# Token gathering of a two-layer mixture-of-experts block: one stage of eight matmul groups, or a first part ahead of the experts and three parts inside them

## The chip, the cores and the metric

One core of a Trainium2 chip runs the whole program. The metric is the device time of one execution in microseconds, from the first to the last instruction and what lies around them; the median of several executions is compared.

## The reference, cut to what matters

Two layers, each an attention mixer and a mixture of 32 experts over 256 tokens of width 1024 in float32. The change is in the second half of each layer.

```python
def grouped_moe(h, w_router, w_gate, w_up, w_down):
    ...
    xb = jnp.concatenate([hf, jnp.zeros((1, D), hf.dtype)], axis=0)[buf_tok]
    xb = xb.reshape(n_blocks, MOE_BLOCK, D)
    def expert_block(args):
        xblk, e = args
        return (jax.nn.silu(xblk @ w_gate[e]) * (xblk @ w_up[e])) @ w_down[e]
    ...
    out = jnp.zeros((T + 1, D), h.dtype).at[buf_tok].add(yb * buf_w[:, None].astype(h.dtype))
```

Every token goes to two experts. The 512 pairs of a token and an expert are sorted by expert, each expert takes its rows, and the results go back to the tokens with their weights.

## The kernel before, in words

The layers run one after the other. In each, the mixer (normalisation, projections, 16 heads, output projection) is followed by a second normalisation, the router and the experts. A sorted list of 512 slots holds the token and expert pairs; expert e reads a window of W = 64 slots from its start. The starts are computed on the chip and lie in a small integer table.

**Gathering.** `route` on TensorE (lines 1440 to 1495) computes router scores, transposes h to token-major form (`h2`), counts and prefix-sums the selection (CNT, POS, START), issues WARM[3] = 14 transposes that feed nothing (`keep_clock`, line 1262), and then gathers: for each of the 8 chunks of 128 channels, two accumulating matmuls (line 1494) multiply a 128x128 tile of `h2` by the 128x512 selection matrix `sel_s` (512 slots). A float32 matmul is two passes on the engine, each with its own weight load, so the stage is 32 passes of 512 columns. ScalarE (line 835) copies the even chunks from PSUM to `xs`, VectorE (line 1200) the odd ones. VectorE builds `sel_s` before (lines 1124 to 1127) and the table after it (lines 1129 to 1137, semaphore `s_tab`). GpSimd copies the first 64 slots of each chunk to `xblk` for expert 0 (lines 652 to 655), and for each later expert reads the start from the table and copies its window (`tokens`, line 664), two experts ahead through two buffers.

**Experts.** `expert(e)` on TensorE (lines 1549 to 1570): gate and up (`gate_up`, line 1501, 16 matmuls each), combine of expert e-2 (line 1534), down of expert e-1 (line 1522), transposes of the hidden rows (lines 1510 and 1512). Bank DOWN of PSUM takes the result of down, and VectorE copies it out (`result`, line 1159, `s_yc`). ScalarE does tanh (line 840) and the copy of the transposed hidden rows (line 844); VectorE does the rest of the activation (lines 1151 and 1153). The first 8 experts (`HEAD`) are written out, then a loop of 4 rounds runs 6 each, then two calls finish.

**Weights.** Each expert has three blocks of 2 MB: gate, up, down. The SyncE queue loads them in order of use into 9 buffers (`stream_expert`, line 562, and the loop at line 627). The order is gate 0, up 0, gate 1, up 1, down 0, gate 2, up 2, down 1, and so on, 96 per layer; the load at place q waits until TensorE has used the block at place q-9. After the last expert block the queue goes on with the weights of the next layer.

**Overflow.** If some expert has more than 64 tokens, a second path redoes the layer in a loop over 32 experts, each with NBLK = 4 blocks written out one after the other. Every engine reads the largest count from the table after its experts and jumps over this path; on TensorE the read is at line 1580 and the path ends at line 1605. It is not taken here. After the jump comes the normalisation of the next layer (`norm`, lines 1264 to 1280), whose matmuls (line 1270) use squares that ScalarE makes (line 723) of the x that VectorE has updated (line 1229).

Of the kernel before, what the change touches and what calls it, by code (L numbers as in the profile page):

```python
# [13 lines left out]
P = 128  # L14
D = 1024
T = 256
# [177 lines left out]
def psum_groups():  # L194
# [3 lines left out]
    for l in range(DEPTH):  # L198
# [28 lines left out]
        g += [("XS", l, c) for c in range(DC)]  # L227
# [31 lines left out]
def build(nc, x, c, w_ada, b_ada, g_mix, w_in, qn_a, kn_a, qn_b, kn_b, w_pa, w_pb, w_out, g_ffn,  # L259
# [7 lines left out]
    with ctx:  # L267
# [148 lines left out]
        s_xsa = sem("xs_even_ready")  # L416
        s_xsv = sem("xs_odd_ready")
# [22 lines left out]
        def released(g):  # L440
# [41 lines left out]
            if k == "XS":  # L482
                return [(XC[r[1] % 2], 4 * l + r[1] // 2 + 1)]
# [160 lines left out]
        def _(pool):  # L644
            pool.memset(wr_sb[:, DC:DC + 3, :], 0.0).then_inc(s_wz, 1)

            for l in range(DEPTH):
# [4 lines left out]
                for cc in range(DC):  # L652
                    pool.wait_ge(XC[cc % 2], 4 * l + cc // 2 + 1)
                    ins = pool.tensor_copy(xblk[:, 0, cc, :], xs[:, cc, 0:W])
                ins.then_inc(s_xb, 1)
# [3 lines left out]
                def tokens(e, j, first_use):  # L659
                    if not first_use:  # L660
                        pool.wait_ge(s_ud, e + (NE * l - 1))
                    first = pool.value_load(tables[l][0:1, e:e + 1] if isinstance(e, int) else tables[l][0:1, bass.ds(e, 1)],
                                            min_val=0, max_val=SLOTS)
                    pool.tensor_copy(xblk[:, j], xs[:, :, bass.ds(first, W)]).then_inc(s_xb, 1)  # L664

                tokens(1, 1, True)
# [22 lines left out]
        def _(act):  # L689
# [100 lines left out]
            for l in range(DEPTH):  # L790
# [41 lines left out]
                for cc in range(0, DC, 2):  # L832
                    g = ("XS", l, cc)
                    full_wait(act, g)
                    act.activation(xs[:, cc, 0:SLOTS], ps(g)[:, :], ACT.Copy).then_inc(s_xsa, 1)
# [9 lines left out]

                def step(e, j):

                    n = e + NE * l
                    tanh_gate(n, j, s_ud, s_th)
                    hidden_T(n, j, s_hd, s_hx)  # L850
# [27 lines left out]
        def _(dve):  # L878
# [188 lines left out]
            def route(l):  # L1067
# [56 lines left out]
                for t in range(TT):  # L1124
                    link(dve.tensor_scalar(sel_t[:, t], iota, rt[:, 5, t:t + 1], None, ALU.is_equal))
                    dve.scalar_tensor_tensor(sel_s[:, t], iota, rt[:, 6, t:t + 1], sel_t[:, t],
                                             ALU.is_equal, ALU.add).then_inc(s_S, 1)
# [10 lines left out]

                oh = lambda r, t: rt[:, r, t * NE:(t + 1) * NE]
# [31 lines left out]
            for l in range(DEPTH):  # L1171
# [25 lines left out]
                for cc in range(1, DC, 2):  # L1197
                    g = ("XS", l, cc)
                    full_wait(dve, g)
                    dve.tensor_copy(xs[:, cc, 0:SLOTS], ps(g)[:, :]).then_inc(s_xsv, 1)  # L1200
# [38 lines left out]
        def _(pe):  # L1239
# [194 lines left out]
            def route(l):  # L1434
# [51 lines left out]
                for cc in range(DC):  # L1486
                    g = ("XS", l, cc)
                    begin(g)
                    if cc == 0:
                        pe.wait_ge(s_h2, 4 * l + 4)  # L1490
                    for t in range(TT):
                        if cc == 0:
                            pe.wait_ge(s_S, TT * l + t + 1)
                        ins = pe.matmul(ps(g)[:, :], h2[:, t, cc, :], sel_s[:, t], start=(t == 0), stop=(t == TT - 1))  # L1494
                    full_inc(ins, g)
# [43 lines left out]
            def experts(l):  # L1539
# [8 lines left out]
                def expert(e, i):  # L1548
# [5 lines left out]
                    if e < NE:  # L1554
                        pe.wait_ge(s_xb, n + 1)
                        for g in range(2):
                            gate_up(g, weights(("wg", "wu")[g], e, more), bank[GU + j], xblk[:, j], (s_gd, s_ud)[g])
# [7 lines left out]
                    if 1 <= e <= NE:  # L1565
                        pe.wait_ge(s_hx, n)
                        down(weights("wd", e - 1, more), 1 - j, s_yd)
# [4 lines left out]

                for e in range(HEAD):
# [6 lines left out]
                count = pe.value_load(tables[l][0:1, NBLK * NE:NBLK * NE + 1], min_val=0, max_val=T)  # L1580
# [99 lines left out]
```

## Time and profile before

| | us |
|---|---|
| median of 3 runs | 1478.73 (1476.99 to 1483.6) |
| profiled execution, its own time | 1480.32 |
| its span, first to last instruction | 1478.6 |
| TensorE busy (matmul) | 1419.9 (96%) |
| VectorE, ScalarE, GpSimd busy | 411.0, 229.9, 43.8 |
| DMA, mean over the span | 345 GB/s |
| DMA while the experts run | 427 GB/s |

The page splits the span in 40 slices of 37 us; the experts of layer 0 lie from 304 to 749 us, those of layer 1 from 1024 to 1469 us. Busy shares say which engine worked, not which one the others waited for: both TensorE and the DMA are near full while the experts run, so the order of releases has to be read. Lines are those of the kernel before; PE is a matmul pass, PEld its weight load, which overlaps the pass before; SPq is the queue of SyncE that issues the loads. Matmuls are pipelined, so a pass is shown longer than the distance from one to the next.

### The profile page before, as it was taken

What the parts mean: (1) busy time and instruction counts of PE and PEld (TensorE: products, weight loads), DVE (VectorE), ACT (ScalarE), POOL (GpSimd) and SP (SyncE); (2) the same over time, 40 slices, a digit from 0 to 9 for tenths busy, and PEclk for the clock granted to TensorE, in tenths of its full rate; (3) what the DMA queues carried; (4) which work ended last, traced back from release to release, by engine and by line L of the source; (5) the groups of instructions that cost most, each with busy time, mean ns of one, the idle gap of its engine ahead of it and who ended that gap; (6) DMA issues with size and microseconds to landing.
All of it is one profiled execution on the core that took longest, in us unless ns stands there. A gap on an engine that the chain in (4) does not pass through costs nothing.

```text
span 1478.6 us, 21790 instructions
## 1 busy us (share of the span) xinstructions
PE 1419.9 (96%) x9104; PEld 873.1 (59%) x9104; DVE 411.0 (28%) x1175; ACT 229.9 (16%) x478; POOL 43.8 (3%) x86
## 2 busy tenths in 40 slices
PE   6999999999999999999989999999999999999997
PEld 4446779855555555554455477896555555555453
DVE  1485522511111111111137742223111111111112
ACT  1234520200000000000023343011000000000000
POOL 0000000000000000000000000000000000000000
PEclk9999999999999999999999999999999999999999
DMA  9956886169999999999997655731999999999994
GB/s 370 382 218 271 311 345 245 58 260 428 426 427 426 428 429 428 430 428 429 423 350 278 233 218 189 277 114 60 429 427 426 428 428 428 430 427 430 427 429 204
DMA packets 62594, 509.85 MB, mean 345 GB/s; under 512 B 7872, under 2 KB 10688, under 8 KB 31808
## 3 DMA queue, kind: packets, MB, share of 16 engines
q1 hardware_dynamic: 60496, 507.83, 83.3%
q10 hardware_dynamic: 2032, 1.10, 0.2%
q8 instruction: 47, 0.77, 0.2%
q14 instruction: 19, 0.16, 0.0%
HBM read 507.81 MB, written 1.05 MB: 344 GB/s over the span
## 4 chain that ended last, share of the span: by engine, by line
PE 77%; DMA 17%; DVE 4%; ACT 1%; issue 1%; DVEq 0%; SPq 0%; ACTq 0%; POOLq 0%; POOL 0%
PE bank L1501 25%; DMA extra<-in_w_up_dram 16%; PE bank L1522 11%; PE bank L1317 7%; PE bank L1390 7%; PE bank L1534 6%; PE bank L1425 4%; PE bank L1406 4%; PE bank L1494 2%; PE bank L1262 2%; PE bank L1355 1%; PE bank L1270 1%; PE bank L1510 1%; PE bank L1373 1%; PE bank L1294 1%; PE bank L1344 1%
## 5 line engine op out<-in xcount | busy, mean ns | idle before, releaser
L1501 PE MATMUL bank<-ring,hT 128*64 128x256 f32 x3392 | 400.6, 390 | 13.4 <-DMA ring<-in_w_up_dram 10.7
L1501 PEld LDWEIGHTS bank<-ring,hT 128*64 128x64 f32 x3392 | 235.8, 134 | 160.5 <-DMA ring<-in_w_up_dram 16.5
L1151 DVE SCALAR_TENSOR_TENSOR work<-work,bank 128x256 f32<-128x256 f32 x64 | 26.9, 420 | 482.0 <-ACT work L840 482.0
L1522 PE MATMUL bank<-ring,work 128*64 128x512 f32 x672 | 153.4, 598 | 0.0
L1534 PE MATMUL bank<-work,hT 64*128 64x256 f32 x1024 | 127.9, 389 | 2.0 <-DVE hT L1159 2.0
L1317 PE MATMUL bank<-ring,hT 128*128 128x512 f32 (+1 forms) x320 | 128.3, 561 | 1.3 <-ACT hT L730 1.3
L1390 PE MATMUL bank<-hT,ring 128*128 128x256 f32 x512 | 117.7, 384 | 0.0
L1159 DVE COPY hT<-bank 128x512 f32<-128x512 f32 x64 | 44.2, 691 | 258.0 <-PE bank L1522 258.0
L1534 PEld LDWEIGHTS bank<-work,hT 64*128 64x128 f32 x1024 | 93.6, 186 | 37.1 <-issue 24.3
L1390 PEld LDWEIGHTS bank<-hT,ring 128*128 128x128 f32 x512 | 96.0, 192 | 12.7 <-issue 0.7
L1317 PEld LDWEIGHTS bank<-ring,hT 128*128 128x128 f32 x320 | 61.2, 193 | 66.4 <-issue 62.3
L1522 PEld LDWEIGHTS bank<-ring,work 128*64 128x64 f32 x672 | 44.5, 136 | 85.9 <-issue 85.9
L844 ACT ACTIVATE work<-bank 128x512 f32<-128x512 f32 x64 | 38.2, 598 | 365.2 <-PE bank L1512 365.2
L840 ACT ACTIVATE work<-bank 128x256 f32<-128x256 f32 x64 | 24.6, 384 | 449.3 <-PE bank L1501 449.3
L1501 PE MATMUL bank<-extra,hT 128*64 128x256 f32 x704 | 83.8, 388 | 5.8 <-DMA extra<-in_w_up_dram 5.8
L1522 PE MATMUL bank<-extra,work 128*64 128x512 f32 x352 | 80.4, 598 | 1.4 <-ACT work L844 1.4
L1501 PEld LDWEIGHTS bank<-extra,hT 128*64 128x64 f32 x704 | 50.0, 134 | 36.9 <-DMA extra<-in_w_up_dram 8.6
L1425 PE MATMUL bank<-work,ring 128*128 128x256 f32 x256 | 61.5, 402 | 0.0
L1425 PEld LDWEIGHTS bank<-work,ring 128*128 128x128 f32 x256 | 61.3, 336 | 0.1
L664 POOL COPY hT<-work 128x512 f32 x62 | 38.4, 620 | 765.0 <-PE bank L1501 737.6
L1406 PE MATMUL bank<-work,ring 128*128 128x256 f32 x256 | 56.5, 380 | 0.0
L919 DVE SCALAR_TENSOR_TENSOR ring<-ring,cond 128x2048 f32<-128x2048 f32 x20 | 46.8, 2350 | 25.2 <-ACT ring L713 25.2
(173 smaller groups left out, 996.1 us busy)
## 6 DMA issues: line engine op xcount, KB each, us to landing
ring<-in_w_gate_dram SPq DMA_DIRECT2D x64, 2048.0 KB, 27.1
ring<-in_w_up_dram SPq DMA_DIRECT2D x42, 2048.0 KB, 27.9
ring<-in_w_down_dram SPq DMA_DIRECT2D x42, 2048.0 KB, 29.6
ring<-in_w_ada_dram SPq DMA_DIRECT2D x24, 2048.0 KB, 12.5
extra<-in_w_up_dram SPq DMA_DIRECT2D x22, 2048.0 KB, 29.1
extra<-in_w_down_dram SPq DMA_DIRECT2D x22, 2048.0 KB, 28.5
ring<-in_w_in_dram SPq DMA_DIRECT2D x16, 2048.0 KB, 12.0
ring<-in_w_out_dram SPq DMA_DIRECT2D x4, 2048.0 KB, 13.5
```

The source lines that it names most:

```text
L664: pool.tensor_copy(xblk[:, j], xs[:, :, bass.ds(first, W)]).then_inc(s_xb, 1)
L844: act.activation(hx[:, j], bank[HID][:, :], ACT.Copy).then_inc(s_ready, 1)
L919: dve.scalar_tensor_tensor(wt[:, 0, :], wt[:, 1, :], cond[:, 2 * cp + 1:2 * cp + 2], wt[:, 0, :], ALU.mult, ALU.add).then_inc(s_asum, 1)
L1159: dve.tensor_copy(yb[:, j].rearrange("p (j q) -> p j q", j=4), bank[DOWN][:, :].rearrange("p (q j) -> p j q", j=4)).then_inc(s_copied, 1)
L1262: pe.transpose(bank[NBANK - 1][:, 0:P], ident, ident)
L1317: ins = pe.matmul(ps(g)[:, 0:n], hT[:, cc, t * P:(t + 1) * P], wt[:, cc, :], start=(cc == 0), stop=(cc == DC - 1))
L1390: ins = pe.matmul(ps(g)[:, (m % 2) * T:(m % 2 + 1) * T], wt[:, cc, (m % 4) * P:(m % 4 + 1) * P], hT[:, cc, :], start=(cc == 0), stop=(cc = ...
L1406: ins = pe.matmul(ps(g)[:, u * T:(u + 1) * T], wt[:, k, m * P:(m + 1) * P], yT[:, br, k, :], start=(k == 0), stop=(k == 3))
L1425: ins = pe.matmul(ps(g)[:, u * T:(u + 1) * T], wt[:, k, cc:D:DC], gth[:, 0, 4 * half + k, :], start=(half == 0 and u == 0 and k == 0), sto ...
L1501: ins = pe.matmul(dst[64 * half:64 * half + 64, g * 256:g * 256 + 256], xb[:, cc, :], wv[:, cc, :, half, :], start=(cc == 0 and g == 0), s ...
L1522: ins = pe.matmul(bank[DOWN][64 * out_half:64 * out_half + 64, :], hx[:, j, v * P + 64 * half:v * P + 64 * half + 64], wv[:, m, :, out_hal ...
L1534: ins = pe.matmul(bank[ACC + cc // 2][:, (cc % 2) * T:(cc % 2 + 1) * T], yb[rows, j, k * P:(k + 1) * P], hx[rows, j, 2 * P:2 * P + T], sta ...
```

## The change

- The gather is split into four parts of 128 slots. Part 0 stays ahead of the experts: 16 matmuls of 128 columns in two groups (channels 0 to 3 and 4 to 7), copied out by ScalarE and VectorE. Parts 1 to 3 are done in halves within experts 0 to 5, between gate and up, 8 matmuls of 128 columns each, into bank DOWN; ScalarE copies each half to `xs` (`tokens_out`).
- The selection matrix is built for columns 0 to 127, then the table, then for columns 128 to 511.
- Expert 0 reads `xs` directly; GpSimd's eight copies for it are gone, and GpSimd waits for the parts before experts 2, 4 and 6.
- New waits on TensorE: on the copy of part 0 before expert 0, on `s_Sl` and `s_xsp` before a gather in an expert and before down, and the wait for `s_yc` ahead of the gather in experts 2 to 5, where it was ahead of combine.
- TensorE reads the largest count before the experts, not after them, and the four blocks of its overflow path are an inner loop.

```diff
         g += [("MS", l, 1), ("RB", l, 1)]
         g += [("RT", l)] + [("H2", l, q) for q in range(4)]
         g += [("CNT", l), ("POS", l), ("START", l)]
-        g += [("XS", l, c) for c in range(DC)]
+        g += [("XS", l, c) for c in range(2)]
         g += [("MOE", l)]
     g += [("FIN", q) for q in range(4)]
     return g
...
                 pool.memset(xs[:, :, SLOTS:SPAD], 0.0).then_inc(s_pad, 1)
                 pool.wait_ge(s_pad, l + 1)
-                for cc in range(DC):
-                    pool.wait_ge(XC[cc % 2], 4 * l + cc // 2 + 1)
-                    ins = pool.tensor_copy(xblk[:, 0, cc, :], xs[:, cc, 0:W])
-                ins.then_inc(s_xb, 1)
                 pool.wait_ge(s_tab, l + 1)
                 def tokens(e, j, first_use):
                     if not first_use:
                         pool.wait_ge(s_ud, e + (NE * l - 1))
+                    if isinstance(e, int) and e in (2, 4, 6):
+                        pool.wait_ge(s_xsp, 6 * l + e)
                     first = pool.value_load(tables[l][0:1, e:e + 1] if isinstance(e, int) else tables[l][0:1, bass.ds(e, 1)],
                                             min_val=0, max_val=SLOTS)
                     pool.tensor_copy(xblk[:, j], xs[:, :, bass.ds(first, W)]).then_inc(s_xb, 1)
+                for s in XC:
+                    pool.wait_ge(s, l + 1)
                 tokens(1, 1, True)
                 def step(e, j):
...
                     full_wait(act, g)
                     act.activation(h2[:, q // 2, 4 * (q % 2):4 * (q % 2) + 4, :],
                                    ps(g)[:, :].rearrange("p (c n) -> p c n", c=4), ACT.Copy).then_inc(s_h2, 1)
-                for cc in range(0, DC, 2):
-                    g = ("XS", l, cc)
-                    full_wait(act, g)
-                    act.activation(xs[:, cc, 0:SLOTS], ps(g)[:, :], ACT.Copy).then_inc(s_xsa, 1)
+                g = ("XS", l, 0)
+                full_wait(act, g)
+                act.activation(xs[:, 0:4, 0:P], ps(g)[:, :].rearrange("p (c s) -> p c s", c=4), ACT.Copy).then_inc(s_xsa, 1)
                 act.wait_ge(s_tab, l + 1)
                 def tanh_gate(e, j, s_done, s_tanh):
...
                     act.wait_ge(s_done, e + 1)
                     act.activation(hx[:, j], bank[HID][:, :], ACT.Copy).then_inc(s_ready, 1)
+                def tokens_out(n):
+                    part, half = 1 + n // 2, n % 2
+                    act.wait_ge(s_xsg, 6 * l + n + 1)
+                    act.activation(xs[:, 4 * half:4 * half + 4, part * P:(part + 1) * P],
+                                   bank[DOWN][:, :].rearrange("p (c s) -> p c s", c=4), ACT.Copy).then_inc(s_xsp, 1)
+
                 def step(e, j):
                     n = e + NE * l
+                    if isinstance(e, int) and e < 6 and e != 1:
+                        tokens_out(e)
                     tanh_gate(n, j, s_ud, s_th)
+                    if isinstance(e, int) and e == 0:
+                        tokens_out(1)
                     hidden_T(n, j, s_hd, s_hx)
                 for e in range(HEAD):
...
                 dve.tensor_reduce(rt[:, 5, 0:TT], p2(4), AX.X, ALU.add)
                 link(dve.tensor_reduce(rt[:, 6, 0:TT], p2(7), AX.X, ALU.add))
-                for t in range(TT):
-                    link(dve.tensor_scalar(sel_t[:, t], iota, rt[:, 5, t:t + 1], None, ALU.is_equal))
-                    dve.scalar_tensor_tensor(sel_s[:, t], iota, rt[:, 6, t:t + 1], sel_t[:, t],
-                                             ALU.is_equal, ALU.add).then_inc(s_S, 1)
+                def gather_matrix(cols, s_ready):
+                    for t in range(TT):
+                        ins = dve.tensor_scalar(sel_t[:, t, cols], iota[:, cols], rt[:, 5, t:t + 1], None, ALU.is_equal)
+                    link(ins)
+                    for t in range(TT):
+                        ins = dve.scalar_tensor_tensor(sel_s[:, t, cols], iota[:, cols], rt[:, 6, t:t + 1], sel_t[:, t, cols],
+                                                       ALU.is_equal, ALU.add)
+                    ins.then_inc(s_ready, 1)
+
+                gather_matrix(slice(0, P), s_S)
                 full_wait(dve, ("START", l))
                 st = ps(("START", l))
...
                                             ALU.add, ALU.min)
                 ins.then_inc(s_tab, 1)
+                gather_matrix(slice(P, SLOTS), s_Sl)
                 oh = lambda r, t: rt[:, r, t * NE:(t + 1) * NE]
                 dve.tensor_copy(rt[:, RANK, :], ps(("POS", l))[:, TT * NE:2 * TT * NE]).then_inc(s_slot, 1)
                 for t in range(TT):
...
                 route(l)
                 for b in BATCHES[l][2:]:
                     take_mod(b)
-                for cc in range(1, DC, 2):
-                    g = ("XS", l, cc)
-                    full_wait(dve, g)
-                    dve.tensor_copy(xs[:, cc, 0:SLOTS], ps(g)[:, :]).then_inc(s_xsv, 1)
+                g = ("XS", l, 1)
+                full_wait(dve, g)
+                dve.tensor_copy(xs[:, 4:8, 0:P], ps(g)[:, :].rearrange("p (c s) -> p c s", c=4)).then_inc(s_xsv, 1)
                 n = NE * l
                 dve.wait_ge(s_Wm, l + 1)
                 for e in range(2):
...
                 ins = pe.matmul(ps(g)[:, 0:NE], ccol[:, :], upper[0:NE, 0:NE], start=True, stop=True)
                 full_inc(ins, g)
                 keep_clock(l, WARM[3])
-                for cc in range(DC):
-                    g = ("XS", l, cc)
+                pe.wait_ge(s_h2, 4 * l + 4)
+                pe.wait_ge(s_S, l + 1)
+                for half in range(2):
+                    g = ("XS", l, half)
                     begin(g)
-                    if cc == 0:
-                        pe.wait_ge(s_h2, 4 * l + 4)
+                    full_inc(gather(ps(g), 0, half), g)
+
+            def gather(dst, part, half):
+
+                for k in range(4):
                     for t in range(TT):
-                        if cc == 0:
-                            pe.wait_ge(s_S, TT * l + t + 1)
-                        ins = pe.matmul(ps(g)[:, :], h2[:, t, cc, :], sel_s[:, t], start=(t == 0), stop=(t == TT - 1))
-                    full_inc(ins, g)
+                        ins = pe.matmul(dst[:, k * P:(k + 1) * P], h2[:, t, 4 * half + k, :],
+                                        sel_s[:, t, part * P:(part + 1) * P], start=(t == 0), stop=(t == TT - 1))
+                return ins
+
             def gate_up(g, wt, dst, xb, s):
                 wv = wt.rearrange("p (c n u v) -> p c n u v", c=DC, u=2, v=2)
...
                     more, later = (0, 0) if i is None else (i * 32, i * UNROLL)
                     n = later + (e + NE * l)
                     if e < NE:
-                        pe.wait_ge(s_xb, n + 1)
-                        for g in range(2):
-                            gate_up(g, weights(("wg", "wu")[g], e, more), bank[GU + j], xblk[:, j], (s_gd, s_ud)[g])
+                        if e:
+                            pe.wait_ge(s_xb, n - l)
+                            xb = xblk[:, j]
+                        else:
+                            for s in XC:
+                                pe.wait_ge(s, l + 1)
+                            xb = xs[:, :, 0:W]
+                        gate_up(0, weights("wg", e, more), bank[GU + j], xb, s_gd)
+                        if e < 6:
+                            if e == 0:
+                                pe.wait_ge(s_Sl, l + 1)
+                            if e == 1:
+                                pe.wait_ge(s_xsp, 6 * l + 1)
+                            if e >= 2:
+                                pe.wait_ge(s_yc, n - 1)
+                            gather(bank[DOWN], 1 + e // 2, e % 2).then_inc(s_xsg, 1)
+                        gate_up(1, weights("wu", e, more), bank[GU + j], xb, s_ud)
                     if e == 1:
                         pe.wait_ge(s_hb, n)
                         pe.wait_ge(s_swe, n)
...
                         combine(j, s_cb, e == 2, False)
                     if 1 <= e <= NE:
                         pe.wait_ge(s_hx, n)
+                        if e < 6:
+                            pe.wait_ge(s_xsp, 6 * l + e + 1)
                         down(weights("wd", e - 1, more), 1 - j, s_yd)
                     if 1 <= e < NE:
                         pe.wait_ge(s_hb, n + 1)
                         pe.wait_ge(s_swe, n + 1)
                         hidden_T(j, s_hd)
+                pe.wait_ge(s_tab, l + 1)
+                count = pe.value_load(tables[l][0:1, NBLK * NE:NBLK * NE + 1], min_val=0, max_val=T)
                 for e in range(HEAD):
                     expert(e, None)
                 with pe.Fori(0, ROUNDS) as i:
...
                         expert(HEAD + j, i)
                 for e in (NE, NE + 1):
                     expert(e, None)
-                count = pe.value_load(tables[l][0:1, NBLK * NE:NBLK * NE + 1], min_val=0, max_val=T)
                 with pe.If(count > overflow_at):
                     f = fb[l]
...
                     pe.sem_inc(f["down"], 1)
                     pe.sem_inc(f["up"], 1)
                     with pe.Fori(0, NE) as e:
-                        pe.wait_ge(f["landed"], e * 48 + 48)
-                        for b in range(NBLK):
+                        with pe.Fori(0, NBLK) as b:
                             n = e * NBLK + (b + 1)
+                            pe.wait_ge(f["landed"], e * 48 + 48)
                             pe.wait_ge(f["x"], n)
                             gate_up(0, ring[:, 0, :], bank[GU], xblk[:, 0], None)
                             gate_up(1, ring[:, 1, :], bank[GU], xblk[:, 0], f["up"])
```

## Rows read from the trace of the kernel before

**Rows 1.** The page: share of each engine, and its slices (DMA):

```profile
PE 1419.9 (96%) x9104; PEld 873.1 (59%) x9104; DVE 411.0 (28%) x1175; ACT 229.9 (16%) x478; POOL 43.8 (3%) x86
...
DMA  9956886169999999999997655731999999999994
```

**Rows 2.** Chain in time, layer 0: start, duration, what, passes:

```profile
602.32 39.64 DMA extra<-in_w_up_dram
...
686.06 3.87 PE bank L1501 x32
...
730.10 3.85 PE bank L1501 x32
```

**Rows 3.** Timeline of SyncE: start, duration, the load issued, while experts run:

```profile
308.52 0.33 SPq L562 DMA_DIRECT2D ring<-in_w_up_dram  x1
...
378.33 0.33 SPq L627 DMA_DIRECT2D ring<-in_w_down_dram  x1
...
391.83 0.33 SPq L627 DMA_DIRECT2D ring<-in_w_down_dram  x1
```

**Rows 4.** Windows: length, busy us (instructions) PE, PEld, DVE, ACT, POOL; clock, DMA:

```profile
300.00:306.00 6.00, 4.67 (x20) 2.23 (x20) 2.33 (x6) 0.60 (x1) 1.38 (x4) 1.00 0.00 0
360.00:480.00 120.00, 120.00 (x892) 65.18 (x890) 19.85 (x45) 8.45 (x17) 5.56 (x9) 1.00 1.01 427
286.00:289.00 3.00, 3.00 (x14) 2.94 (x15) 2.83 (x9) 0.00 (x0) 0.00 (x0) 0.50 0.00 0
```

**Rows 5.** Timeline of TensorE around the gather; in brackets idle time and releaser:

```profile
304.64 11.10 PE L1501 MATMUL bank<-ring,hT 128*64 128x256 f32 x96 [1.33 <-POOL hT L654]
...
1024.35 11.10 PE L1501 MATMUL bank<-ring,hT 128*64 128x256 f32 x96 [1.36 <-POOL hT L654]
```

**Rows 6.** Chain in time around the gather: passes of 512 and of 128 columns:

```profile
289.58 12.03 PE bank L1494 x28
...
262.88 3.57 PE bank L1270 x32
...
273.40 3.04 PE bank L1447 x24
...
951.91 30.57 PE bank L1425 x128
```

**Rows 7.** Timeline of VectorE in the gather: matrix, table, last copy, slot weights:

```profile
287.91 0.75 DVE L1126 SCALAR_TENSOR_TENSOR work<-con,work 128x512 f32<-128x512 f32 x1
...
290.59 0.17 DVE L939 SCALAR_TENSOR_TENSOR mscale<-mod,g_sb 128x8 f32<-128x8 f32 x1
...
303.35 0.69 DVE L1200 COPY work<-bank 128x512 f32<-128x512 f32 x1 [2.74 <-PE bank L1494]
```

**Rows 8.** Loads issued at line 562: us from issue to landing:

```profile
DMA to landing us min/median/max: 7.3/13.1/40.7
```

**Rows 9.** TensorE from layer 0 to layer 1: timeline, and its sequencer at line 1580:

```profile
746.64 2.00 PE L1534 MATMUL bank<-work,hT 64*128 64x256 f32 x16 [0.80 <-DVE hT L1159]
753.73 5.34 PE L1270 MATMUL bank<-con,hT 128*128 128x128 f32 x32 [5.10 <-issue]
...
L1580 PEldq SEQ_ASSERT  x2: 26/26/27, 747.5 to 1467.2; - x2
```

**Rows 10.** Same stretch: ScalarE's timeline, and a window of TensorE at the lower clock:

```profile
749.20 3.16 ACT L723 ACTIVATE hT<-xT 128x256 f32<-128x256 f32 x8 [8.51 <-DVE xT L1229]
...
754.00:756.00 2.00, 2.00 (x11) 2.00 (x10) 0.00 (x0) 0.00 (x0) 0.00 (x0) 0.50 1.11 379
```

**Rows 11.** DMA queues, packets and MB, in windows 480:750, 748:753, 360:480:

```profile
q1 hardware_dynamic: 9745, 115.14, 100.8%
...
q8 instruction: 1, 0.02, 1.3%
...
q8 instruction: 8, 0.13, 0.4%
```

**Rows 12.** End of layer 1: timeline of TensorE:

```profile
1471.92 1.94 PE L1655 MATMUL bank<-con,xT 128*128 128x128 f32 x16 [3.42 <-DVE xT L1229]
```

More of the change, by code:

```diff
@@ L415, in build @@
         s_pad = sem("xs_pad_cleared")
-        s_xsa = sem("xs_even_ready")
-        s_xsv = sem("xs_odd_ready")
+        s_xsa = sem("xs_first_part_low_ready")
+        s_xsv = sem("xs_first_part_high_ready")
+        s_xsg = sem("xs_later_parts_gathered")
+        s_xsp = sem("xs_later_parts_ready")
+        s_Sl = sem("gather_matrix_later_parts_ready")
         s_xb = sem("expert_tokens_ready")
@@ L482, in released @@
             if k == "XS":
-                return [(XC[r[1] % 2], 4 * l + r[1] // 2 + 1)]
+                return [(XC[r[1]], l + 1)]
             assert k == "MOE"
```

## The prediction, made before the change was run

> **What bounds the kernel now.** I read the page's shares and slices first: TensorE is busy for 96% of the span, and the DMA slices show a 9 all through the experts [rows 1]. Shares don't say which of the two ends a stage, so I read the chain in time next. It is TensorE's until 602.32; then three stretches of some 40 us are a load of an up block, each followed by the 3.87 us that TensorE needs for it [rows 2]. From one such landing to the third after it (686.06 to 730.10) lie nine loads of 2 MB, 44.04 us, so 4.894 us a load. So the experts of a layer have two limits. TensorE takes 13.5 us an expert (the same release comes at 378.33 and 391.83 [rows 3]), the DMA 3 x 4.894 = 14.7 us. TensorE starts with nine blocks in store and loses 1.2 us of lead an expert. Not starved, it would end up 22 at 602.32 and start up 31 at 602.32 + 9 x 13.5 - 3.7 = 720.1; the load lands at 730.10. Both limits hang on one event: the first release of a buffer. The DMA moves nothing between 300 and 306 [rows 4], its first load is issued at 308.52, when gate 0 is done [rows 3], and from then on it has always work, 427 GB/s [rows 4]. What comes before gate 0 therefore delays the whole stage.
>
> The third thing to see is between the layers. TensorE ends its last combine at 748.64 and starts the next matmul at 753.73, with "issue" as releaser, though ScalarE's first square is there at 749.6 [rows 9, 10]. Its sequencer was done with the count, and at the jump over the overflow path, at 747.5 [rows 9].
>
> **Part 1, the gather ahead of the experts.** Before: 32 passes of 512 columns, 12.03 / 28 = 0.430 us each [rows 6], 13.7 us, starting at 289.42 behind the WARM transposes. After: 32 passes of 128 columns. No row shows these; the nearest are L1270 (weights and columns of the same 128x128 shape), 3.57 / 32 = 0.112 us, and L1447, 3.04 / 24 = 0.127 us [rows 6]; the first has the same operand layout and waits for nothing, so I take it: 3.6 us, between 3.6 and 4.1. The stage ends at 293.1 rather than 303.3. The start doesn't move: the transposes run until then at the 1.2 GHz level (clock 0.50 in 286 to 289 [rows 4]), and the next stretch runs at 2.4 GHz in both kernels. VectorE must be ready. It ends matrix, table and its other work at 290.8 in layer 0 [rows 7]; in the new order the same columns cost some 1 us more in start-ups (eight instructions for four), 291.8, so the copy of half 1 waits for TensorE and not for VectorE; were the cover gone, each us late would be 1 us. The copy takes 0.69 [rows 7], and TensorE starts expert 0 at 294.0. Before, GpSimd's copy stood between, with TensorE starting at 304.64 [rows 5]. Gain: 10.6 us. Layer 1 has the same picture 719.7 us later [rows 5].
>
> TensorE's read of the count moves to this place. It takes under 1 us of its sequencer, which runs ahead of the matmuls (at line 1580 it was done at 747.5, with the last combine ending at 748.64 [rows 9]). It lies beside the passes of part 0: nothing, at most 0.8 if the sequencer isn't ahead. GpSimd and SyncE are passed by no new step; GpSimd loses eight copies and copies for expert 1 during gate 0.
>
> **Part 2, the gathers inside experts 0 to 5.** Each is 16 passes, 16 x 0.112 = 1.8 us (1.7 to 2.0), nothing hides it, six make 10.7 us. The waits: the gather of expert 0 needs columns 128 to 511 of the matrix. Matrix and table together ended by 289.6 before (288.66 and 1 us of table [rows 7]), with 1 us of start-ups by 290.6; they are used at 297.7. From expert 2 on, TensorE waits for the copy of down's result before the gather, not before combine; VectorE does it in 0.69 us, and 4.3 us of transposes and gate lie between. Down waits for ScalarE's copy of the gathered half, of the size of VectorE's of 0.69 us, with up in between, 32 passes or 11.10 / 3 = 3.7 us [rows 5]. Behind that wait on ScalarE stands tanh, which up releases later still. GpSimd's window of experts 2, 4 and 6 waits for a copy that ends within the expert before, some 8 us ahead of need. So the waits cost nothing; if all covers failed, about 0.9 us each.
>
> **What becomes of the stage.** Gate 0 releases its buffer at 308.52 - 10.6 = 297.9. But TensorE now releases three buffers in 13.5 + 1.8 = 15.3 us, slower than the DMA's 14.7, while gathers last. The release of down 4 stays where it was: 378.33 - 10.6 + 10.7 = 378.4. Before, the DMA was behind the releases there; the load issued at 378.33 and its 68 followers up to up 31 need 69 x 4.894 = 337.7 us. After, they start with an almost empty queue: 378.4 + 337.7 = 716.1, plus a start loss. A lone load needs 7.3 us [rows 8], 2.4 more than 4.894: 718.5. Before, 85 loads from 308.52 to 730.10 took 421.6 where 85 x 4.894 = 416.0, a loss of 5.6: 721.7. TensorE's own limit for up 31 is 720.1 - 10.6 + 10.7 = 720.2. The bounds are 720.2 and 721.7; I take the upper, since the stretch of before that shows a start showed that loss. So up 31 starts 8.4 us earlier, what follows is the same, and two layers give **16.8 us**. Most of TensorE's 10.6 is given back as gathers, but where it was starved by 10 us; what gains is the DMA's early start.
>
> **Part 3, the jump.** After 747.5 the instruction queue moves one packet between 748 and 753, and none between 480 and 750, where the loop runs [rows 11]. So the landing place of the jump isn't on chip, and its fetch ends at 753.7. In 360 to 480, eight packets go with 892 + 890 recorded instructions [rows 4, 11], some 220 a packet. A block of the overflow path is, by the code, some 200 matmuls and loads; four are 3.6 packets, one is one. The code right behind a place in straight code must be there already, since straight code doesn't stall. The new landing place is about one packet on, so I expect no fetch: TensorE starts with the squares at 749.6. With ScalarE making one in 0.395 us (3.16 / 8 [rows 10]) and TensorE's four passes taking 0.45, it ends at 749.6 + 3.6 = 753.2, where before 753.73 + 5.34 = 759.07 [rows 9], half of it at the 1.2 GHz level after the pause [rows 10]. Gain: **5.8 us**, once; at the end of layer 1 TensorE waits for VectorE anyway [rows 12]. Next late is nothing of the DMA's: the next weights were issued long before. If the fetch stays, 0 to 0.4. The Trainium skill, "Runtime: NRT & Kernel Launch", section "Instruction fetch mechanics", says that a taken branch whose target isn't in the current two-page window (pages of 16 KiB) forces a fetch before execution goes on. The trace agrees: 0.77 MB in 47 packets, one after the jump.
>
> Sum: 2 x 8.4 + 5.8 = 22.6. The profiled execution took 1480.32 for a span of 1478.6, the median is 1478.73; from the median, 1478.7 - 22.6 = **1456.1 us**.
>
> **Rivals.**
> The jump stalls all the same (the change doesn't do this part): for it, that a jump decided by data may always refetch; against it, that the expert loop jumps back over some 1200 instructions (1782 in 120 us, 81 us a round [rows 4]) without a packet [rows 11]. 1478.7 - 16.8 = 1461.9.
> The handshakes through bank DOWN show: 0.9 us in each of 12 gathers, against it the covers of 3.7 us and more. 1456.1 + 10.8 = 1466.9.
> Slower than before: the weight loads of the short passes don't hide behind them. Every tile of `h2` is loaded four times where once was enough, and where the load of a 128-column tile did not hide fully, at L1425, a pass took 30.57 / 128 = 0.239 [rows 6]. At 0.239 a gather costs 3.8 us and the first part 7.6: the 12 gathers cost 24 more than forecast, the two starts 8: 1456.1 + 32 = 1488. It decides from 0.112 + 22.6 / 256 = 0.20 us a pass on. Against it, L1270 loads a new tile for every pass at 0.112; L1425 reads its columns from memory with a step of 8, these don't. The Trainium skill, "TensorE: Matmul & The Clock Gate", section "LDWEIGHTS (loading the stationary operand)", puts a weight load at its columns over 1.2 in ns, 107 for 128 columns. By it, fully exposed loads would be 107 ns a pass, an estimate of 1483; fully hidden ones leave the sum as it is, and L1270's 0.112 speaks for that.
>
> **How the numbers follow.** Forecast 0.66; jump stalls 0.18; handshakes 0.08; loads not hidden 0.04; the rest (0.04) for something unseen, half of it no change. Low end: both layers at TensorE's limit or a little below (3 us), and 2 us of what runs of one kernel differ by: 1451. High end: the jump's 1461.9 with passes at 0.127 (0.24 us x 12 + 1 = 4 more) and a little of the handshakes: 1467. A difference of 0.5% (7.4 us) is about what a measurement can tell from none. Faster 0.92, same 0.03, slower 0.05.
>
> **What would show it.** Gate 0 at 294.0 with VectorE's copy as releaser; the first load at 297.9; a gather at 1.8 us between gate and up; down 4's release near 378.4; the DMA's waits starting only near expert 30; up 31 at 721.7; line 1270's successor starting 1 us after the last combine, at clock 1.00, with no packet of the instruction queue ahead of it. Wrong would be: passes above 0.13 us, TensorE idle before down or before a gather, or "issue" of 5 us after the combine.

## The result, and the profile after

The changed kernel takes 1467.15 us (median of 7 runs, 1460.33 to 1471.22) against 1483.2 for the kernel before beside it (7 runs, 1476.99 to 1484.6): ratio 0.9898, 95% interval 0.9868 to 0.9927. That is 1.0% faster, where 22.6 of 1478.7 us, 1.5%, was forecast. Profile against profile the span went from 1478.6 to 1465.4, 13.2 us less; the forecast time of 1456.1 was too low, and the measured median lies just above the stated range (1467.0). Lines in the changed kernel: the gather's matmuls are L1515, gate and up L1524, down L1545, combine L1557, the first matmuls of a normalisation L1288, the idle transposes L1280, the read of the count L1613, ScalarE's copy of a gathered half L851.

The page, shares and slices (answers to [rows 1]):

```profile
PE 1423.8 (97%) x9296; PEld 886.7 (61%) x9296; DVE 408.1 (28%) x1177; ACT 233.5 (16%) x484; POOL 39.6 (3%) x70
...
DMA  9956886179999999999997654733999999999995
...
PE 88%; DMA 6%; DVE 4%; ACT 1%; issue 1%; DVEq 0%; SPq 0%; ACTq 0%
```

192 matmul passes more, as the change says, and the same bytes. The chain by engine (last line) has 6% of DMA, where the page before had 17%:

```profile
PE 77%; DMA 17%; DVE 4%; ACT 1%; issue 1%; DVEq 0%; SPq 0%; ACTq 0%; POOLq 0%; POOL 0%
```

The experts are now TensorE's nearly to their end. The chain in time, layer 0 (answers to [rows 2] and, for the gather, [rows 6]):

```profile
289.77 3.59 PE bank L1515 x32
295.49 5.45 PE bank L1524 x32
...
337.21 3.77 PE bank L1524 x32
342.97 3.77 PE bank L1524 x32
348.67 3.58 PE bank L1545 x16
352.84 3.77 PE bank L1524 x32
...
681.09 7.42 PE bank L1524 x64
688.53 38.23 DMA extra<-in_w_up_dram
726.80 3.84 PE bank L1524 x32
```

There is one stretch of DMA instead of three, and it comes at up 31. Its load landed at 726.77, 3.3 us earlier than before; 8.4 were forecast. TensorE around gate 0, with idle time and releaser (answers to [rows 5]):

```profile
283.17 0.60 PE L1481 MATMUL bank<-con,work 128*32 128x128 f32 x4 [0.23 <-DVE work L1117]
...
289.61 3.74 PE L1515 MATMUL bank<-work 128*128 128x128 f32 x32
295.49 5.45 PE L1524 MATMUL bank<-ring,work 128*64 128x256 f32 x32 [2.15 <-issue]
300.87 2.05 PE L1515 MATMUL bank<-work 128*128 128x128 f32 x16
302.85 3.85 PE L1524 MATMUL bank<-ring,work 128*64 128x256 f32 x32
```

Gate 0 comes at 295.49, 2.15 us after the gather, with "issue" and not VectorE's copy as its releaser, and takes 5.45 us where up 0 right behind it, the same 32 passes, takes 3.85. A window of it (columns as in [rows 4]) shows why it is slow:

```profile
297.00:299.00 2.00, 2.00 (x13) 1.31 (x11) 0.00 (x0) 0.00 (x0) 0.00 (x0) 0.50 0.00 0
```

The granted clock is 0.50, the 1.2 GHz level. And TensorE's sequencer at the line of the count's read (number, least, median and greatest ns, start in layers 0 and 1) shows what "issue" was:

```profile
L1613 PEldq TENSOR_LOAD <-table x2: 310/398/486, 294.5 to 1005.0; - x2
L1613 PEldq FUSED_REGOPS  x2: 156/160/165, 295.1 to 1005.3; - x2
L1613 PEldq SEQ_ASSERT  x2: 26/27/28, 295.3 to 1005.5; - x2
```

The read starts at 294.5, after VectorE's copy has ended at 294.07, and gate 0 follows it. VectorE's copy (answer to [rows 7]) and SyncE's loads (answers to [rows 3]):

```profile
293.38 0.69 DVE L1218 COPY work<-bank 128x512 f32<-128x512 f32 x1 [1.92 <-PE bank L1515]
```

```profile
300.96 0.33 SPq L565 DMA_DIRECT2D ring<-in_w_up_dram  x1
...
367.92 0.33 SPq L630 DMA_DIRECT2D extra<-in_w_down_dram  x1
...
383.55 0.33 SPq L630 DMA_DIRECT2D ring<-in_w_down_dram  x1
397.05 0.33 SPq L630 DMA_DIRECT2D ring<-in_w_down_dram  x1
...
1011.21 0.33 SPq L565 DMA_DIRECT2D ring<-in_w_up_dram  x1
```

The first load goes out at 300.96 (forecast 297.9); an expert takes 383.55 - 367.92 = 15.63 us with a gather (forecast 15.3) and 13.50 without; down 4 is released at 383.55 (forecast 378.4). Between the layers (answers to [rows 9, 10]):

```profile
743.33 2.00 PE L1557 MATMUL bank<-work,hT 64*128 64x256 f32 x16 [0.79 <-DVE hT L1178]
...
746.45 3.81 PE L1288 MATMUL bank<-con,hT 128*128 128x128 f32 x32 [1.13 <-ACT hT L726]
```

The first matmul of layer 1 comes 1.1 us after the last combine, with ScalarE's square as releaser, where it had come 5.1 us after. One packet of the instruction queue still moves behind the jump, but at 747.3, when TensorE is at work again.

### The profile page after: what moved, and what is told of

The parts are those of the page before. It is cut to its first block, busy times and chain, and to the rows that moved or that the text cites. A ratio compares the mean times of both kernels' runs of the same rounds, so it can differ in the third digit from the quotient of the medians.

```text
span 1465.4 us, 22174 instructions
## 1 busy us (share of the span) xinstructions
PE 1423.8 (97%) x9296; PEld 886.7 (61%) x9296; DVE 408.1 (28%) x1177; ACT 233.5 (16%) x484; POOL 39.6 (3%) x70
## 4 chain that ended last, share of the span: by engine, by line
PE 88%; DMA 6%; DVE 4%; ACT 1%; issue 1%; DVEq 0%; SPq 0%; ACTq 0%
PE bank L1524 30%; PE bank L1545 14%; PE bank L1557 8%; PE bank L1408 7%; PE bank L1335 7%; DMA extra<-in_w_up_dram 5%; PE bank L1443 4%; PE bank L1424 4%; PE bank L1515 2%; PE bank L1280 2%; PE bank L1533 1%; PE bank L1373 1%; PE bank L1288 1%; PE bank L1391 1%; PE bank L1312 1%; PE bank L1362 1%
## 5 line engine op out<-in xcount | busy, mean ns | idle before, releaser
L1524 PE MATMUL bank<-ring,hT 128*64 128x256 f32 x3264 | 385.1, 390 | 0.3 <-DMA ring<-in_w_up_dram 0.3
L1524 PEld LDWEIGHTS bank<-ring,hT 128*64 128x64 f32 x3264 | 223.2, 134 | 141.3 <-issue 9.9
L1545 PE MATMUL bank<-ring,work 128*64 128x512 f32 x672 | 153.4, 598 | 0.0
L1557 PE MATMUL bank<-work,hT 64*128 64x256 f32 x1024 | 127.9, 389 | 2.0 <-DVE hT L1178 2.0
L1408 PE MATMUL bank<-hT,ring 128*128 128x256 f32 x512 | 119.4, 388 | 0.0
L1557 PEld LDWEIGHTS bank<-work,hT 64*128 64x128 f32 x1024 | 93.6, 186 | 37.1 <-issue 24.3
L1408 PEld LDWEIGHTS bank<-hT,ring 128*128 128x128 f32 x512 | 97.1, 195 | 13.3 <-issue 0.7
L1545 PEld LDWEIGHTS bank<-ring,work 128*64 128x64 f32 x672 | 44.5, 136 | 85.9 <-issue 85.9
L1524 PE MATMUL bank<-extra,hT 128*64 128x256 f32 x704 | 83.7, 388 | 1.9 <-DMA extra<-in_w_up_dram 1.9
L1545 PE MATMUL bank<-extra,work 128*64 128x512 f32 x352 | 80.4, 598 | 1.4 <-ACT work L846 1.4
L1524 PEld LDWEIGHTS bank<-extra,hT 128*64 128x64 f32 x704 | 48.9, 134 | 32.7 <-DMA extra<-in_w_up_dram 2.9
```

What stands on the lines that cost most here:

```text
L1408: ins = pe.matmul(ps(g)[:, (m % 2) * T:(m % 2 + 1) * T], wt[:, cc, (m % 4) * P:(m % 4 + 1) * P], hT[:, cc, :], start=(cc == 0), stop=(cc = ...
L1524: ins = pe.matmul(dst[64 * half:64 * half + 64, g * 256:g * 256 + 256], xb[:, cc, :], wv[:, cc, :, half, :], start=(cc == 0 and g == 0), s ...
L1545: ins = pe.matmul(bank[DOWN][64 * out_half:64 * out_half + 64, :], hx[:, j, v * P + 64 * half:v * P + 64 * half + 64], wv[:, m, :, out_hal ...
L1557: ins = pe.matmul(bank[ACC + cc // 2][:, (cc % 2) * T:(cc % 2 + 1) * T], yb[rows, j, k * P:(k + 1) * P], hx[rows, j, 2 * P:2 * P + T], sta ...
```

## The experiments

Executions differ by up to 3.5 us in their first 280 us, so a place in a layer is also given as a distance from the first count matmul of its router (L1481, 283.17 above; L1463 at 282.99 before). From there to the first load it is 25.5 us before and 17.8 after in layer 0.

**The changed kernel again**, unaltered, as the measure for the runs beside it.

> The changed kernel unaltered, as the measure for the runs beside it. Both theories: span near 1465 us, gate 0 of layer 0 starting some 1.4 us after VectorE's last copy with "issue" as its releaser and running at the 1.2 GHz level (5.4 us where 3.7 is usual), first load of the stage at 301.0.

Span 1467.0, ratio 0.9899 (0.9864 to 0.9934). Layer 0 is as in the first profile of it: 5.44 us for gate 0, first load at 17.8 from the count. In layer 1, gate 0 followed a pause of 2.0 us too but took 3.85 us, at the higher level. There the lower level had come earlier, in the gather, whose 32 passes took 4.57 us instead of 3.74:

```profile
1001.05 4.57 PE L1515 MATMUL bank<-work 128*128 128x128 f32 x32
1007.63 3.85 PE L1524 MATMUL bank<-ring,work 128*64 128x256 f32 x32 [2.01 <-issue]
```

**The read ahead of the waits.**

> The changed kernel with TensorE's read of the largest count moved a few lines up, ahead of the waits for the freed banks. Theory (the read stands behind the waits for the copies of part 0, and the pause that it makes lets the clock fall): the read lies beside the gather's passes, gate 0 starts at 294.1 rather than 295.5, keeps the clock at 1.00 and ends at 297.8, so the first load goes out 3.1 us earlier, down 4 is released 3.1 us earlier (380.4), up 31 lands 3.1 us earlier (723.7), and two layers give 6.2 us. Rival (the sequencer pays for the read wherever it stands, say because the engine drains for it): gate 0 starts at the same 295.5, the pause lies before the gather or within it, gain 0.

```diff
             def experts(l):
+                pe.wait_ge(s_tab, l + 1)
+                count = pe.value_load(tables[l][0:1, NBLK * NE:NBLK * NE + 1], min_val=0, max_val=T)
                 begin(("MOE", l))
                 pe.wait_ge(s_arow, (4, ADA_BATCHES)[l])
                 ...
-                pe.wait_ge(s_tab, l + 1)
-                count = pe.value_load(tables[l][0:1, NBLK * NE:NBLK * NE + 1], min_val=0, max_val=T)
                 for e in range(HEAD):
```

Timeline of TensorE and of SyncE, layer 0:

```profile
289.77 3.77 PE L1515 MATMUL bank<-work 128*128 128x128 f32 x32
294.69 3.84 PE L1524 MATMUL bank<-ring,work 128*64 128x256 f32 x32 [1.15 <-DVE work L1218]
```

```profile
298.56 0.33 SPq L565 DMA_DIRECT2D ring<-in_w_up_dram  x1
```

The releaser is VectorE's copy now, the pause 1.15 us, and gate 0 takes 3.84 us. The first load goes out at 15.2 from the count rather than 17.8: 2.6 us earlier, not 3.1, since the copy and its hand-offs take 1.15 us where I had taken 0.7. In layer 1 it is 15.3 against 16.1 in the run above, whose gate 0 was not slow. Up 31 of layer 0 lands at 724.25, 2.7 us before the run above. Span 1463.2, 3.8 less where 6.2 was expected; ratio 0.9897 (0.9864 to 0.9930), which is too wide to tell 3 us from none, so the gain is shown by the distances in the trace and not by the times. The theory of the read holds in the trace: the read stood behind a wait. `begin(("MOE", l))` waits for every bank of PSUM to be free, those of the gather's two groups among them, so for both copies, and the read was written behind it.

**The pause filled, the read left.**

> The changed kernel with 14 idle transposes put between the gather of part 0 and the waits for its copies. Theory (two separate losses at gate 0, 1.4 us of the count's read and 1.7 us of the lower clock, which comes from the pause of 2.2 us): gate 0 starts where it did, 2.2 us after the gather's end, but the pause that TensorE sees is 0.6 us, the clock stays at 1.00, gate 0 takes 3.8 us instead of 5.4, the first load goes out 1.7 us earlier. Rival (the clock falls for the short passes of the gather, not for the pause): gate 0 takes 5.4 us as before.

```diff
             def experts(l):
+                keep_clock(l, 14)
                 begin(("MOE", l))
```

Timelines of TensorE and SyncE:

```profile
293.17 1.69 PE L1280 MATMUL bank<-con 128*128 128x128 f32 x14
295.45 3.84 PE L1524 MATMUL bank<-ring,work 128*64 128x256 f32 x32 [0.59 <-issue]
```

```profile
299.33 0.33 SPq L565 DMA_DIRECT2D ring<-in_w_up_dram  x1
```

Gate 0 starts at the same place, at full clock: 1.6 us are the clock's. What is left against the run with the read ahead is 16.2 - 15.2 = 1.0 us, the read's own (0.7 in layer 1). One execution, span 1463.8, time 1465.51. Over the runs that have a pause of 2 us at gate 0 (the changed kernel twice and the three others below that keep the read in place), gate 0 was slow in five of ten cases; with a pause of 1.3 us or less, in none of six. Whether it comes differs from one execution to the next, and it goes with where the lower level was just before: in four of the five cases that stayed fast it had come in the gather (4.2 to 4.6 us for its passes). Where the gather's passes took 3.7 to 3.9 us, gate 0 behind a pause of 2 us was slow in five of six cases. Only two of the six cases with a short pause are of that kind, so at gate 0 the pause is likely but not shown as what lets the clock fall. Another place agrees: in the heads of layer 1 TensorE pauses for 2.39 us in all ten traces, and the lower level comes behind it in seven.

**The four blocks written out again.**

> The changed kernel with the four blocks of the overflow path on TensorE written out again. Theory (the jump over 3.6 packets of code needs a fetch, over one it doesn't): the first matmul of the next layer's normalisation starts 7 us after the last combine rather than 1.1, one packet of the instruction queue lies in between, the mean square is there 5.5 us later; span 5.5 us longer. Rival (what helped is that the count was read earlier, not the length of the jump): nothing is lost, or 0.8 us at most.

```diff
                     with pe.Fori(0, NE) as e:
-                        with pe.Fori(0, NBLK) as b:
+                        pe.wait_ge(f["landed"], e * 48 + 48)
+                        for b in range(NBLK):
                             n = e * NBLK + (b + 1)
-                            pe.wait_ge(f["landed"], e * 48 + 48)
```

TensorE between the layers:

```profile
742.20 2.00 PE L1557 MATMUL bank<-work,hT 64*128 64x256 f32 x16 [0.80 <-DVE hT L1178]
748.65 5.10 PE L1288 MATMUL bank<-con,hT 128*128 128x128 f32 x29 [4.46 <-ACT hT L726]
754.19 0.49 PE L1288 MATMUL bank<-con,hT 128*128 128x128 f32 x3 [0.44 <-issue]
```

The pause is back, 4.5 us where 7 was expected, and the sum of squares is ready 754.68 - 744.20 = 10.5 us after the last combine, where it is 750.26 - 745.33 = 4.9 in the changed kernel and 10.4 in the one before. Nothing of the gain came from reading the count earlier. (The profile calls ScalarE the releaser of the first one; its first square was there long before.) Span 1472.2, ratio 0.9952 (0.9931 to 0.9974): this is the change without the shorter path, in the main the gather's part.

**The inner loop alone**, in the kernel before.

> The kernel before with the inner loop alone, the read of the count left at the end, the gather as it was. Theory (length of the jump): mean square of layer 1's first normalisation 5 us earlier than before, span 5 us shorter (1473.5), everything in the experts unchanged. Rival (early read): nothing gained, the pause of 5.1 us stays.

TensorE between the layers:

```profile
745.32 2.00 PE L1534 MATMUL bank<-work,hT 64*128 64x256 f32 x16 [0.80 <-DVE hT L1159]
748.44 3.81 PE L1270 MATMUL bank<-con,hT 128*128 128x128 f32 x32 [1.13 <-ACT hT L723]
```

The other part alone: pause 1.1 us, 4.9 us to the sum of squares, span 1471.9, ratio 0.9958 (0.9938 to 0.9979). 0.9952 x 0.9958 = 0.9910, beside 0.9898 for both, which lies within the intervals: the parts add up.

A packet of the instruction queue moves behind the jump in all four traces. It comes at 751.0 before and at 745.8 with the blocks written out again, and TensorE starts some 2.7 us after it. It comes at 749.8 here and at 747.3 in the changed kernel, after TensorE has started. So the length of the path that is jumped over makes the pause; that the pause is a wait for this packet fits the order of events, but isn't shown by itself.

**Each gather in an expert done twice.**

> The changed kernel with each gather inside experts 0 to 5 done twice in a row. Theory (a pass costs 0.112 us there as elsewhere, and 0.33 us go for changing from gate's shape to the gather's and back): 16 passes more add 1.8 us, so the distance of two experts' gates goes from 15.6 to 17.4 us; down 4 is released 10.7 us later, up 31 starts 10.7 us later in each layer, span 1488. Rival (each pass costs 0.133 us inside the experts): 2.1 us more, 17.75 us an expert, up 31 12.8 us later, span 1492.

```diff
+                            gather(bank[DOWN], 1 + e // 2, e % 2)
                             gather(bank[DOWN], 1 + e // 2, e % 2).then_inc(s_xsg, 1)
```

SyncE's loads at the releases of down 3 and down 4, then TensorE at up 31:

```profile
376.48 0.33 SPq L630 DMA_DIRECT2D extra<-in_w_down_dram  x1
...
393.89 0.33 SPq L630 DMA_DIRECT2D ring<-in_w_down_dram  x1
```

```profile
737.35 3.85 PE L1524 MATMUL bank<-extra,hT 128*64 128x256 f32 x32 [0.96 <-DMA extra<-in_w_up_dram]
```

An expert takes 17.41 us, 1.78 more for 16 more passes, so 0.111 us a pass; up 31 starts 10.6 us later than in the changed kernel, span 1488.6, both as the theory had them.

**One matmul in place of a gather.** Parts 1 to 3 of the tokens are not gathered.

> The changed kernel with one matmul of 128 columns in place of the eight of each gather inside the experts: parts 1 to 3 of the tokens are not gathered. Theory (the gathers slow the releases while the DMA's queue is empty; without them the DMA alone sets the end): down 4 is released 9.4 us earlier, but up 31 lands only 4.2 us earlier in each layer, at 300.96 + 421.6 = 722.6; TensorE is starved again for the last ten experts. Rival (the end follows the gathers' full time): up 31 9.4 us earlier, at 717.4.

```diff
-                            gather(bank[DOWN], 1 + e // 2, e % 2).then_inc(s_xsg, 1)
+                            pe.matmul(bank[DOWN][:, 0:P], h2[:, 0, 0, :], sel_s[:, 0, 0:P], start=True,
+                                      stop=True).then_inc(s_xsg, 1)
```

SyncE's first load and those at the releases of down 2, down 3 and down 4:

```profile
294.47 0.33 SPq L565 DMA_DIRECT2D ring<-in_w_up_dram  x1
...
339.70 0.34 SPq L630 DMA_DIRECT2D ring<-in_w_down_dram  x1
...
353.62 0.33 SPq L630 DMA_DIRECT2D extra<-in_w_down_dram  x1
...
367.68 0.33 SPq L630 DMA_DIRECT2D ring<-in_w_down_dram  x1
```

An expert takes 14.06 us for 2 passes. With 15.63 for 16 and 17.41 for 32, all three lie on 13.50 + 0.34 + 0.11 a pass: an inserted group costs 0.34 us besides its passes. Up 31 lands at 677.26 + 40.14 = 717.40, 422.9 us after the first load; in the changed kernel 726.77 - 300.96 = 425.8. So the gathers delay the end by 2.9 us in layer 0 (2.6 in layer 1), not by the 9.4 that TensorE saves on them, and TensorE is starved again in three stretches. The theory said 4.2; that 0.34 + 0.22 us an expert were still there may be the rest. Up 31 lands at the rival's 717.4, but by chance: in this execution the count came 3.3 us earlier than in the changed kernel's, and the idle transposes and gate 0 both ran at the higher level, which gave 3.2 more. Counted from the first load, as above, the rival misses. The two layers together bound what a cheaper gather inside the experts could bring at 5.5 us. The time, 1454.79 in one execution, is lower by more than that because of the clock.

**The read ahead and four idle transposes instead of fourteen.**

> A candidate that beats both: the changed kernel with the read moved up and 4 idle transposes instead of 14 ahead of the gather, since the first part of the matrix is ready at 287.5, two us before the gather starts. Theory: the gather starts 2 us earlier but runs half of its passes at the 1.2 GHz level, ends 1.1 us earlier, gate 0 starts 1.1 us earlier than in read_ahead (293.5), clock 1.00; first load 297.4; two layers give 2.2 us more than read_ahead. Rival (the start waits for VectorE, which still builds the table and the rest of the matrix until 291.5 and the copy of half 1 comes after): the same 294.7 as read_ahead.

The edit, beside that of the read ahead of the waits:

```diff
-WARM = (30, 12, 42, 14)
+WARM = (30, 12, 42, 4)
```

Timelines of TensorE and SyncE:

```profile
281.47 0.60 PE L1481 MATMUL bank<-con,work 128*32 128x128 f32 x4 [0.22 <-DVE work L1117]
...
285.93 4.81 PE L1515 MATMUL bank<-work 128*128 128x128 f32 x32
291.92 0.45 PE L1524 MATMUL bank<-ring,work 128*64 128x256 f32 x2 [1.18 <-DVE work L1218]
```

```profile
295.79 0.33 SPq L565 DMA_DIRECT2D ring<-in_w_up_dram  x1
```

The gather takes 4.8 us instead of 3.7, a part of it at the lower level, but starts 2 us earlier. The first load is at 14.3 from the count in both layers, 0.9 and 1.0 us less than with the read ahead alone. VectorE's copy has a pause ahead of it still. 1462.26 us (6 runs), ratio 0.9871 (0.9849 to 0.9893): the fastest that computes the whole output. The intervals of this and of the changed kernel (0.9898) overlap, so that it beats it is not shown by the times; the distances in the traces speak for it.

## Why the prediction was right and wrong

**What bounds the stage: right.** The end of a layer's experts followed the release of down 4: up 31 landed 342.9 to 343.9 us after it in both layers of every run with the new gather, but for the one with a single matmul in a gather's place (349.7), where the DMA was behind the releases already (the load issued at 367.68 took 15.3 us to land). In the changed kernel's layer 0, from that release to up 31's landing it took 726.77 - 383.55 = 343.2 us, where the upper of my two bounds had 337.7 + 5.6 = 343.3. That the 5.6 fits so well is in part luck: it was taken from a start with the DMA idle, but here the DMA was busy (share 0.99 in 378 to 383), and the load issued at 383.55 took 9.5 us to land where the first one took 7.4. TensorE was starved for 1 us a layer, at up 31, as forecast near expert 30.

**Part 1, gate 0 at 294.0: the step that failed first.** The passes were right (3.59 for 32, forecast 3.6), and VectorE was ready. Three things were missing, 3.1 us in layer 0. The count's read was costed at nothing (at most 0.8 us) because the sequencer "runs ahead of the matmuls"; it does, but here it was held by a wait, and the read stood behind the wait for all banks: 1.0 us (0.7 in layer 1). The step took it that "the next stretch runs at 2.4 GHz in both kernels": behind the pause of 2.15 us, of which the read is half, the clock fell in gate 0, 1.6 us. The price is measured; that the pause is the cause is likely, as said above. And the copy with its hand-offs took 1.15 us, 0.5 more than the 0.69 I had. I had the idle time of 1.33 us before gate 0 in the rows and didn't ask what it consisted of.

**Part 2, 1.8 us a gather: a term too small.** It is 2.13: the pass was right (0.111), but a group inserted between two others costs 0.34 us more. Six make 2.0 us. With 3.1 that is the 5.1 us by which down 4 (383.55 for 378.4) and up 31 (726.8 for 721.7) were late. The waits that the change adds don't show, as forecast: TensorE has no idle time around the gathers (busy for 15.00 of the 15 us from 331 to 346). Whether they have a share in the 0.34 was not tested apart.

**Layer 1** gained 5.8 us from its second normalisation to up 31 (467.5 to 461.7) where layer 0 gained 3.5 from the same point: there the clock's fall came once, in gate 0, and not ahead of the gather too. From the first count matmul to the gather's end it took 8.6 us where layer 0 had 10.2. That is luck, and without it layer 1 would have gained 4.2.

**Part 3, the jump: right.** 5.5 us for 5.8: both ways of testing it moved the same 5.5 us, and the rivals that the jump stalls all the same, or that the early read did it, fell. What is shown is that the length of the path decides; the fetch behind it is argued. The prediction has the fetch end at 753.7, but the packet moved at 751.0. It also has the trace agree with the two-page window of the Trainium skill ("Runtime: NRT & Kernel Launch", section "Instruction fetch mechanics"). The packets' size does (0.77 MB in 47). But the expert loop jumps back over some 1200 instructions, more than five packets by the prediction's 220 a packet, and none moves from 480 to 750; that doesn't fit a window of two, and the trace decides. Of the 5.5 us, 1.4 were given back at 835, where the clock fell in the changed kernel's heads (16 passes of L1408 in 5.14 us, 3.46 elsewhere) and not in the profile before. It fell at the same place with the inner loop alone, so this is not the new gather's doing. The account is 3.3 + 5.5 - 1.4 + 5.8 = 13.2 us.

**The rivals.** The handshakes and the unhidden weight loads did not come. By the rule of the Trainium skill ("TensorE: Matmul & The Clock Gate", section "LDWEIGHTS (loading the stationary operand)") exposed loads would have added 107 ns to a pass. The traces have 0.111 us for a whole pass with a new tile, so the loads were hidden. What came was none of the four cases but small terms of parts 1 and 2, on the critical path in both layers; the chance of 0.66 for a sum with all its terms at their cheap ends was too high.

## What to carry to other kernels

A step that is moved to "beside other work" is beside it only if no wait stands ahead of it on its engine: write down the waits that the issuing engine has just collected, those of a bank or buffer release among them. Where a long stage with slack is cut to a short one, the pause behind it becomes a larger share, and what follows it should be priced at both levels of the clock. Code that is never run can still cost when it is jumped over, so a cold path is best kept short.

## What the runs showed of the hardware

A group of matmuls of another shape put between gate and up cost 0.34 us besides its passes, the same for 2, 16 and 32 passes. Whether the change of shape makes it, or the bank and the waits that come with it, was not tested apart. A pause of 2 us on TensorE was followed by the lower clock level in five of ten cases, 3.84 us of passes then taking 5.44; at the same place pauses up to 1.3 us never were, in six cases. The lower level also came without such a pause: the idle transposes ahead of the gather ran at 0.50 (286 to 289 before), with no pause above 0.23 us in the 4 us ahead of them. Behind a jump over some 3.6 packets of instructions, an estimate from the code, TensorE paused for 4.5 to 5.1 us while the DMA was loaded, behind one over a single packet's length for the 1.1 us that the squares take anyway.
